# Conditioning product, scaled tokens and first values in four stages of two contraction tiles

## What was changed

The product with `w_ada` is cut by columns into four stages. Stage s holds the shift and scale columns of contraction tiles 2s and 2s+1, 512 columns in all. VectorE accumulates k = 0 to 3 of each stage, TensorE adds k = 4 to 7 directly as columns, with 128x128 pieces of `w_ada` as the stationary operand and one moving column. After each stage `a_mix` is formed for its two contraction tiles, their tokens are scaled and their values are made. The loads of the value weights are interleaved with the stages. Squares of the tokens start as each token tile lands; two of four token tiles are scaled on VectorE. All low parts of the value weights are made by GpSimd. The transposes of the second token half go behind the values of tile 2 and of tile 3, and the first projection waits for 13 low parts in place of 16. SBUF places move with the stages.

```diff
@@ -131,8 +131,11 @@
     w_hl = [at(f"w_{s}", W0 + (1 + i) * 8 * KB, [P, 2, KD, P], F32R) for i, s in enumerate(("hi", "lo"))]
 
     CS = 72 * KB + 8 * KD * WV
-    wada = at("wada", H0, [P, 4, KD, NT])
-    ada_acc = at("ada_acc", R0 + CS + 8 * KB, [P, 2, NT])
+    QW = 2 * P
+    wada_s01 = at("wada_s01", R0, [P, 2, KD, 2 * QW])
+    wada_s23 = [at(f"wada_s{2 + i}", H0 + i * 32 * KB, [P, KD, S]) for i in range(2)]
+    wada = [wada_s01[:, 0], wada_s01[:, 1], wada_s23[0][:, :, NT:S], wada_s23[1][:, :, NT:S]]
+    ada_acc = at("ada_acc", R0 + CS, [P, 2, 2 * QW])
     posi = at("posi", R0 + CS + 4 * KB, [P, S], I32)
     ang = at("ang", R0 + 24 * KB, [P, S])
     turns = at("turns", R0 + 28 * KB, [P, S])
...
@@ -303,16 +305,14 @@
     chunks += [(13, 0), (13, 1), (14, 0), (14, 1)]
     last_chunk = {n: max(j for j, c in enumerate(chunks) if c[0] == n) for n in range(15)}
 
-    WV_DVE = (2, 3, 4, 5, 6, 7)
     AHEAD = 1
 
-    ADA_PIECES = (2, 2, 2, 4)
-    ADA_ORDER = (0, 2, 1, 3)
-    ADA_DVE = ((0, 0, 4), (2, 0, 4), (1, 0, 6), (3, 0, KD))
-    N_COLS = 1
-    ROW_BANK = (6, 7, 5)
-    N_ACC = len(ADA_DVE)
-    N_WV_AHEAD = 1
+    ADA_PE = 4
+    ADA_PIECES = [((0, ADA_PE), (ADA_PE, KD)) if s == 1 else ((0, ADA_PE), (ADA_PE, 6), (6, KD)) for s in range(4)]
+    N_STAGE = 4
+    N_COLS = N_STAGE
+    N_ACC = N_STAGE
+    N_XN = 4
 
     def va_bank(t):
         return 7 if t % 2 == 0 else 4
@@ -379,6 +379,8 @@
 
     def h_bank(g):
 
+        if g < KD:
+            return g % 3
         return 2 + g % 2 if 2 * KD <= g < 3 * KD else g % 4
 
     def y_bank(t):
...
@@ -480,8 +482,8 @@
             return ctx.enter_context(nc.semaphore(name))
 
         par_in, bc_in = sem("par_in"), sem("bc_in")
-        x_in = [sem("x_in0"), sem("x_in1")]
-        ada_in = [[sem(f"ada_in{j}{i}") for i in range(ADA_PIECES[j])] for j in range(4)]
+        x_in = [sem(f"x_in{t}") for t in range(4)]
+        ada_in = [[sem(f"ada_in{s}{i}") for i in range(len(ADA_PIECES[s]))] for s in range(N_STAGE)]
         ada2_in = [sem("ada2_in0"), sem("ada2_in1")]
         tile_in = [sem(f"tile_in{k}") for k in range(LRING)]
         w_in_s = [sem("w_in_s0"), sem("w_in_s1")]
@@ -490,12 +492,11 @@
         prow_ready, pcols_ok = sem("prow_ready"), sem("pcols_ok")
         ada_used, ada_taken, acc_ready = sem("ada_used"), sem("ada_taken"), sem("acc_ready")
         ada_prod = sem("ada_prod")
-        row_ready, row_ok = sem("row_ready"), sem("row_ok")
         xt_ready, h_hi, h_tmp, h_lo = sem("xt_ready"), sem("h_hi"), sem("h_tmp"), sem("h_lo")
         ssq_ok, var_ok, rms_ok, rstd_ok, xn_ok = (sem("ssq_ok"), sem("var_ok"), sem("rms_ok"), sem("rstd_ok"),
                                                   sem("xn_ok"))
         reduced, tables = sem("reduced"), sem("tables")
-        wv_hi_ok, wv_split, wv_split_d = sem("wv_hi_ok"), sem("wv_split"), sem("wv_split_d")
+        wv_hi_ok, wv_split = sem("wv_hi_ok"), sem("wv_split")
         v_ready, v_hi_ok, v_taken = sem("v_ready"), sem("v_hi_ok"), sem("v_taken")
         ln_args, ln_parts, nlf_ok = sem("ln_args"), sem("ln_parts"), sem("nlf_ok")
         cum_ready, cum_taken, cum_out = sem("cum_ready"), sem("cum_taken"), sem("cum_out")
@@ -551,22 +552,28 @@
         @block.sync
         def _(sp):
 
-            for t in range(4):
-                sp.dma_start(xin[:, t, :], x_v[t]).then_inc(x_in[0], 16)
-            for j in ADA_ORDER:
-                size = KD // ADA_PIECES[j]
-                for i in range(ADA_PIECES[j]):
-                    ks = slice(size * i, size * (i + 1))
-                    sp.dma_start(wada[:, j, ks], w_ada_v[:, ks, j * NT:(j + 1) * NT]).then_inc(ada_in[j][i], 16)
-            for k in range(KD):
+            def load_stage(s):
+                for i, (k0, k1) in enumerate(ADA_PIECES[s]):
+                    for half in range(2):
+                        c0 = half * D + s * QW
+                        sp.dma_start(wada[s][:, k0:k1, half * QW:(half + 1) * QW], w_ada_v[:, k0:k1, c0:c0 + QW])\
+                            .then_inc(ada_in[s][i], 16)
+
+            def load_wv(k):
                 sp.dma_start(wvraw[:, k, 0:VB_W + B_H], w_in_v[:, k, C_VB:C_VB + VB_W + B_H]).then_inc(tile_in[k], 16)
                 sp.dma_start(wvraw[:, k, VB_W + B_H:WV], w_in_v[:, k, C_VA:C_VA + VA_W]).then_inc(tile_in[k], 16)
-            for t in range(4, 8):
-                sp.dma_start(xin[:, t, :], x_v[t]).then_inc(x_in[1], 16)
-
-
-            sp.wait_ge(wv_split, KD - len(WV_DVE))
-            sp.wait_ge(wv_split_d, len(WV_DVE))
+
+            for t in range(4):
+                sp.dma_start(xin[:, t, :], x_v[t]).then_inc(x_in[t], 16)
+            for s in range(N_STAGE):
+                load_stage(s)
+                load_wv(2 * s)
+                load_wv(2 * s + 1)
+            for t in range(4, NTOK):
+                sp.dma_start(xin[:, t, :], x_v[t]).then_inc(tile_in[KD + t - 4], 16)
+
+
+            sp.wait_ge(wv_split, KD)
             def load_unit(n):
                 if n >= 2:
                     sp.wait_ge(w_split, n - 1)
@@ -811,8 +818,6 @@
 
 
             for k in range(KD):
-                if k in WV_DVE:
-                    continue
                 pool.wait_ge(wv_hi_ok, k + 1)
                 pool.tensor_tensor(wv_hl[1][:, k], wvraw[:, k], wv_hl[0][:, k].bitcast(F32), ALU.subtract)\
                     .then_inc(wv_split, 1)
@@ -947,16 +952,18 @@
         @block.scalar
         def _(act):
 
+            def square(t):
+                act.wait_ge(x_in[t] if t < 4 else tile_in[KD + t - 4], 16)
+                if t > 0:
+                    act.wait_ge(ssq_ok, t)
+                nc.scalar.activation(junk[:, :], xin[:, t], ACT.Square, accum_out=ssq[:, t:t + 1]).then_inc(ssq_ok, 1)
+
             def norm_rows(half):
-                act.wait_ge(x_in[half], 64)
-                for t in range(4 * half, 4 * half + 4):
-                    nc.scalar.activation(junk[:, :], xin[:, t], ACT.Square, accum_out=ssq[:, t:t + 1]).then_inc(ssq_ok, 1)
-                    act.wait_ge(ssq_ok, t + 1)
                 act.wait_ge(var_ok, half + 1)
                 nc.scalar.activation(rms[:, 4 * half:4 * half + 4], var[:, 4 * half:4 * half + 4], ACT.Sqrt)\
                     .then_inc(rms_ok, 1)
                 act.wait_ge(rstd_ok, half + 1)
-                for t in range(4 * half, 4 * half + (2 if half else 4)):
+                for t in (4 * half, 4 * half + 1):
                     ins = nc.scalar.activation(xin[:, t], xin[:, t], ACT.Copy, scale=rstd[:, t:t + 1])
                 ins.then_inc(xn_ok, 1)
 
@@ -990,24 +997,24 @@
                 act.wait_ge(tile_in[k], 32)
                 nc.scalar.activation(wv_hl[0][:, k], wvraw[:, k], ACT.Copy).then_inc(wv_hi_ok, 1)
 
+            for t in range(4):
+                square(t)
             norm_rows(0)
-            for i in range(3):
-                act.wait_ge(row_ready, i + 1)
-                nc.scalar.activation(adarow[:, i], PS[0:1, ROW_BANK[i]], ACT.Copy).then_inc(row_ok, 1)
-            for k in range(N_WV_AHEAD):
-                wv_hi_part(k)
-            act.wait_ge(ada_taken, 1)
-            for g in range(KD):
-                h_hi_part(g, a_mix, adac)
-                if g + N_WV_AHEAD < KD:
-                    wv_hi_part(g + N_WV_AHEAD)
-            norm_rows(1)
+            for s in range(N_STAGE):
+                for k in (2 * s, 2 * s + 1):
+                    wv_hi_part(k)
+                    act.wait_ge(ada_taken, s + 1)
+                    h_hi_part(k, a_mix, adac)
+            for t in (4, 5, 6):
+                square(t)
             v_hi_part(0)
             v_hi_part(1)
-            for t in range(2):
-                for g in range(KD + 4 * t, KD + 4 * t + 4):
-                    h_hi_part(g, a_mix, adac)
-                v_hi_part(t + 2)
+            square(7)
+            norm_rows(1)
+            v_hi_part(2)
+            for g in range(KD, 2 * KD):
+                h_hi_part(g, a_mix, adac)
+            v_hi_part(3)
             act.wait_ge(const_ok, 1)
             act.wait_ge(reduced, 2)
             nc.scalar.activation(cs[:, 0], cs[:, 0], ACT.Sin).then_inc(tables, 1)
@@ -1352,31 +1359,34 @@
             nc.vector.tensor_copy(pcols[:, :], PS[:, 5, 0:88]).then_inc(pcols_ok, 1)
             dve.wait_ge(pcols_ok, 1)
 
-            norm_var(0)
-            for nth, (j, k0, k1) in enumerate(ADA_DVE):
-                size = KD // ADA_PIECES[j]
-                if nth >= 2:
-                    dve.wait_ge(row_ready, nth - 1)
-                acc = ada_acc[:, nth % 2]
-                for k in range(k0, k1):
-                    if k % size == 0:
-                        dve.wait_ge(ada_in[j][k // size], 16)
-                    if k == k0:
-                        ins = nc.vector.tensor_scalar(acc, wada[:, j, k], pcols[:, k:k + 1], None, ALU.mult)
+            def scale_rows(half):
+                dve.wait_ge(rstd_ok, half + 1)
+                for t in (4 * half + 2, 4 * half + 3):
```

(192 more changed lines are left out.)

## The program it belongs to

```python
D_MODEL = 1024; SEQ = 1024; BATCH = 1; HEAD_DIM = 64; B_HEADS = 8; A_KV_HEADS = 2; N_ADA = 6
ada = (c @ w_ada[l] + b_ada[l]).reshape(B, N_ADA, D)[:, :, None, :]
shift_m, scale_m, gate_m = ada[:, 0], ada[:, 1], ada[:, 2]
...
h = rms_norm(x, g_pre_mix[l]) * (1.0 + scale_m) + shift_m
proj = h @ w_in[l]
qa, ka, va, qb, kb, vb, f_logit, gate_logit = jnp.split(proj, IN_OFFSETS, axis=-1)
...
```

## Baseline

| | us |
|---|---|
| time, median of 3 runs | 1429.51 |
| lowest and highest | 1428.08, 1429.93 |
| the profiled execution's own time | 1427.62 |
| its span | 1425.9 |

### One profiled run, no edit

The page is one execution under the profiler, slowest core; times in us unless marked ns, Lnnn a source line. Parts: engine busy times, 40 slices in busy tenths (PEclk is TensorE's granted clock), DMA queues, the critical chain, the costliest instruction groups (busy, mean ns, idle before and its releaser), DMA issues.

```text
span 1425.9 us, 19801 instructions
## 1 busy us (share of the span) xinstructions
PE 1396.7 (98%) x6922; PEld 1145.0 (80%) x6922; DVE 986.9 (69%) x1412; ACT 551.0 (39%) x1120; POOL 575.8 (40%) x463
## 2 busy tenths in 40 slices
PE   5999999999999999999999999999999999999998
PEld 2998787777777888888888888888888888888886
DVE  4976798565554666775744896667667766697767
ACT  3711487555552000010433543333333333464443
POOL 1215755233254444333302247776777774100000
PEclk9999999999999999999999999999999999999999
DMA  9500022111322745343342244444334446976773
GB/s 351 153 16 25 15 86 56 52 61 38 111 75 82 177 119 148 114 118 108 104 148 74 75 140 134 140 147 146 123 126 122 131 133 222 312 234 195 249 235 118
DMA packets 174811, 185.69 MB, mean 130 GB/s; under 512 B 15904, under 2 KB 128648, under 8 KB 174096
## 3 DMA queue, kind: packets, MB, share of 16 engines
q1 hardware_dynamic: 168336, 178.87, 40.0%
q10 hardware_dynamic: 6400, 5.83, 1.2%
HBM read 148.98 MB, written 35.69 MB: 130 GB/s over the span
## 4 chain that ended last, share of the span: by engine, by line
PE 91%; DVE 4%; ACT 2%; DMA 1%; issue 1%; SPq 1%; DVEq 0%; ACTq 0%
PE PS L1973 69%; PE PS L2113 10%; PE PS L2194 2%; PE PS L2167 2%; PE PS L2221 2%; PE PS L2222 2%; DMA wada<-in_w_ada_dram 1%; PE PS L1986 1%; PE PS L2150 1%; PE PS L2186 1%; DVE ada_acc L1367 1%; DVE rope_b L1440 1%; SPq L560 0%; PE PS L2289 0%; PE PS L2171 0%
## 5 line engine op out<-in xcount | busy, mean ns | idle before, releaser
L920 POOL TENSOR_TENSOR ws_lo<-s_tmp,ws_hi 128x512 fp32r<-128x512 f32 x76 | 117.6, 1548 | 84.0 <-ACT ws_hi L1217 84.0
L1528 DVE TENSOR_TENSOR pt_lo<-PS,pt_hi 128x512 fp32r<-128x512 f32 (+3 forms) x128 | 74.2, 580 | 78.6 <-ACT pt_hi L1053 78.3
L1973 PE MATMUL PS<-T_hi,ws_hi 128*128 128x512 f32 x320 | 124.5, 389 | 0.0
L1973 PE MATMUL PS<-T_lo,ws_hi 128*128 128x512 f32 x320 | 124.5, 389 | 0.0
L1973 PE MATMUL PS<-T_hi,ws_lo 128*128 128x512 f32 x320 | 124.5, 389 | 0.0
L1973 PE MATMUL PS<-db_hi,da_hi 128*128 128x512 f32 x308 | 119.8, 389 | 0.0
L1973 PE MATMUL PS<-db_lo,da_hi 128*128 128x512 f32 x308 | 119.8, 389 | 0.0
L1973 PE MATMUL PS<-db_hi,da_lo 128*128 128x512 f32 x308 | 119.8, 389 | 0.0
L829 POOL CAST w_hi<-wraw 128x1024 fp32r<-128x1024 f32 x39 | 43.0, 1102 | 184.7 <-PE PS L1973 113.2
L1973 PE MATMUL PS<-act_hi,w_hi 128*128 128x512 f32 x288 | 113.3, 393 | 0.0
L1973 PE MATMUL PS<-act_hi,w_lo 128*128 128x512 f32 x288 | 112.1, 389 | 0.0
(11 more groups left out here) (331 smaller groups left out, 3706.2 us busy)
## 6 DMA issues: line engine op xcount, KB each, us to landing
dn_raw<-ff_dram SPq DMA_DIRECT2D x66, 256.0 KB, 4.3
adaraw<-in_w_ada_dram SPq DMA_DIRECT2D x32, 512.0 KB, 4.1
wraw<-in_w_in_dram SPq DMA_DIRECT2D x25, 512.0 KB
wraw<-in_w_ffn_in_dram SPq DMA_DIRECT2D x24, 512.0 KB, 4.9
ff_dram<-sl SPq DMA_DIRECT2D x22, 512.0 KB, 6.3
w2t<-in_w_ffn_out_dram SPq DMA_DIRECT2D x22, 512.0 KB, 6.7
w2sum_dram<-w2s SPq DMA_DIRECT2D x11, 1024.0 KB, 5.8
dn_raw<-w2sum_dram SPq DMA_DIRECT2D x44, 256.0 KB, 4.5
```

The costliest lines, as they stand in the source:

```text
L920: pool.tensor_tensor(ws_hl[i][1][:, :, :], left(par, i), ws_hl[i][0][:, :, :].bitcast(F32), ALU.subtract)\
L1528: nc.vector.tensor_tensor(pt_hl[gp % 3][1][:, 0:n], PS[:, 4 + gp % 2, 0:n], pt_hl[gp % 3][0][:, 0:n].bitcast(F32), ALU.subtract).then_inc( ...
L1973: ins = nc.tensor.matmul(out_ap, lhs[a], rhs[b], start=first and i == 0, stop=last and i == 2)
```

## Expected

TensorE was taken as the bound from the first projection at 73.15 us, so only that start moves: 1.4 us for later first values, 1.5 for a stall, about 1 for the clock, roughly 4 us slower, 1433.5 us, range 1427 to 1439.

## Measured

Slower: a run takes 1.1% more time than it did.

| | before | after |
|---|---|---|
| time, median us | 1429.12 | 1444.28 |
| lowest and highest | 1428.08, 1429.93 | 1441.67, 1445.37 |
| span of the profiled execution | 1425.9 | 1441.7 |
| TensorE, matmul busy | 1396.7 | 1411.6 |
| TensorE, weight load busy | 1145.0 | 1171.2 |

The kernel became slower by 15.2 us; the ratio is 1.0106, with a 95% interval of 1.0093 to 1.0119. The first projection starts 15.6 us later, so the prologue holds all of it.

What follows compares the result with a forecast made beforehand.

Steps and rivals of the forecast that it cites:

- the clock's term: Prologue: four one-column stretches and waits may lower TensorE's clock, costing another 1 to 3 us; about 1 us entered the sum.
- the 96 matmuls of the first values: Prologue, TensorE: the values of the first two token tiles were to cost 14.3 us.
- The share of work on TensorE: Prologue: TensorE's added matmuls eat the overlap, so the first values end near 56.5 us against 55.1, 1.4 us later.
- The term for the product itself: Conditioning product on TensorE: 16 one-column matmuls and 4 closing ones a stage, some 5.1 us each, 20.5 us in all.
- the hand-overs to ScalarE and VectorE: Stage 0: finished columns pass ScalarE and VectorE in 2.6 us, of which two transpose groups hide 1.0.
- 1.5 us of stall before the values of token tile 2: Second half of the prologue: these values need tile 0's bank emptied, an estimated 1.5 us for copies and subtractions.
- The other side: Prologue: long one-column runs overlap better and loads set the pace; first values end near 50, about 1426 us; faster 0.18.

## Looking back

### Why the prediction was wrong

The measured time is 1444.3 us where 1433.5 us (1427 to 1439) was forecast. The direction was right, slower, but the loss was 15.2 us where about 4 us had been summed up.

**The main cause.** The change makes TensorE's share of the conditioning product in matmuls with a single moving column. During these stretches or at their end the granted clock of TensorE falls to 0.50, the 1.2 GHz level, and the values that follow start at that rate: a group of twelve takes 3.4 us where it takes 1.8 us. With the moving operand widened to 128 equal columns and the order of all work kept, the mean granted clock from 32 to 64 us went from 0.77 to 1.00, the start of the first projection from 88.8 to 81.7 us and the time from 1444.3 to 1436.2 us. So 7 to 8 us of the 15.2 us are the clock. This is a lower bound, as the edit itself made the bias 0.74 us longer in each of stages 1 to 3.

**The step that failed** is the clock's term. It stood at about 1 us in the sum and measured 7 to 8 us. The prediction named the mechanism, from a stretch before the change where the clock was 0.50 for 3 us, and put "1 to 3 us" for all four stretches. Three microseconds at half rate are some 1.5 us lost, so that one row, taken four times, already gives 6 us; no reason was given for less. In the kernel after, the product and closing sums of a stage are 40 records, and at least a whole group of values behind them runs at half rate: 58 of the 96 matmuls of the first values step by 0.27 us, the others by 0.15, some 21 us in all where 14.3 us had been summed up. In stage 0 the low rate lasts through the first group (3.61 us). Why the one stretch before the change was milder is not shown; it had two runs of only 8 such records ahead of it, and waits.

The Trainium skill, "TensorE: Matmul & The Clock Gate", section "What's actually happening", says that the throttled state is the default and that activity releases it. The traces agree: with one column TensorE is shown busy from 32 to 64 us without a gap and is at 0.77 on average; with 128 columns in the same number of matmuls it is at 1.00. A busy TensorE in the profile is thus not yet one that keeps its clock.

**The share of work on TensorE: right in kind, too small in effect.** The prediction said that the overlap would be eaten by TensorE itself and that the first values would end 1.4 us later than before. With 128-column operands and the old order of tokens 4 to 7, so without the clock's loss, they end at 61.9 us, still 7 us later than before. The term for the product itself was good in that kernel: 20.5 us forecast for four stages with their closing sums, and 20.6 us measured. (In the changed kernel itself, at its lower clock, they took 23.4 us. By the row that it cites, 1.07 us for four matmuls, twenty a stage would have been 5.35 us and not 5.1.) That it came out is in part luck, as two errors cancel: at full clock a stage takes 4.5 us, but stage 0's 16 matmuls took 6.2 us where some 4 us had been taken, since TensorE starts at the low rate. What the sum had too small were the hand-overs to ScalarE and VectorE: they stopped TensorE in all four stages, 3.9 us in sum, where 1.6 us in stage 0 had been counted. Another 2.2 us of that kernel's delay are the wider bias, which the changed kernel does not have.

With TensorE's 16 matmuls a stage left out of the 128-column kernel, the time fell from 1436.2 to 1425.8 us, 2.7 us below the kernel before (ratio 0.9981, interval 0.9971 to 0.9990). That kernel leaves out half of the product, so it is a price and not a gain: the share costs 10.4 us on the path.

**The second half of the prologue.** The prediction had 1.5 us of stall before the values of token tile 2, for its bank. In the trace that stall is 0.2 us; token tile 0 is finished 1.2 us ahead of tile 1, so its copies run beside tile 1's last matmuls. There were two others instead: 0.8 us for the scaled tokens 4 to 7, and 1.0 us ahead of the first projection, as the last transposes now stand right before it. With the old order restored and the norm of these tokens done before stage 3, the second half went from 20.2 to 17.9 us. The time went to 1441.1 us, 3.15 us less, of which 2.3 us show in the start of the first projection. The term's size was nearly right, its place was not. The first of the two stalls may be GpSimd's as much as the order's: beside its splits of the projection weights, VectorE's variance and scaling of these tokens took 6.1 us, and 1.6 us where the norm had been moved ahead of stage 3. The two were not separated.

**Data, and the way to a faster time.** The other side had been that loads would set the pace, with the first values done near 50 us and 1426 us in all. Its number is what the kernel without TensorE's share gave (51.1 us and 1425.8 us), but by luck: there VectorE's accumulation and the hand-overs around it set the 7.6 us of a stage, not the loads. The staging does make the overlap that it offers; the half of the product that was put on TensorE takes away more than that.

**What stays open.** The clock (8.1 us) and the share (10.4 us) were taken out one after the other and add up to 18.4 us, which is the loss of 15.2 us and the 2.7 us that the kernel without the share gained on the kernel before, but for 0.6 us between the reference runs; taken out in the other order each could have another size. The 3.15 us of the second half are not a step of this series. Nor was a kernel tried that keeps the whole product in rows of 512 columns within the stages. At full clock the two forms cost TensorE nearly the same: four contraction tiles of 512 outputs took 3.60 us in rows before the change, and about 1 us more to turn them into columns, against 3.57 us in columns after it. And before the change the clock rose within the first row product, at 19.8 us, and stayed at 1.00 until 36.9 us, past the last of them. But it is not shown that a staged kernel that makes the whole product beats the one before.

### What to carry to other kernels

Count a matrix-vector product on TensorE by its form: one moving column against 128x128 stationary pieces costs as much as 128 columns do (0.11 us a record here), fills the engine in the profile, and takes the clock from what follows. When a row of the trace shows what one such stretch costs, multiply it by the number of stretches before rounding it down. Before moving such work onto the engine that bounds the kernel, ask what that engine could do in this time before. And when several stages are overlapped, look at what stands between two stages in each engine's order: one norm whose last tokens came at 49 us cost all of a gain of 10 us.

### What was not expected of the hardware

The rate and the granted clock disagree at the start. In the kernel after, from 16 to 32 us the granted clock is shown as 1.00, but values step by 0.27 us, as they do later at 0.50 (0.15 at 1.00), and 32 one-column records take 6.98 us against 3.57. In the 128-column kernel the low rate ends within stage 0: its transposes take 0.44 us where they took 0.96, and the first values 2.03 us against 3.61. The trace's first entry on the clock lies at 32.4 us in the kernel after and at 22.2 us in the 128-column kernel, just where the steps shorten; ahead of its first entry the view shows 1.00. The Trainium skill, "TensorE: Matmul & The Clock Gate", section "Seeing it yourself", warns that clock events in a trace can be unreliable; here the steps between records were the better witness.

VectorE slows while GpSimd works. The timeline of the kernel after, VectorE at stage 0 (GpSimd idle) and stage 1, and GpSimd beside it; then the variance of token tiles 4 to 7, four numbers a partition, and GpSimd beside that (start us, us, engine, operation):

```profile
15.18 2.33 DVE L1375 SCALAR_TENSOR_TENSOR ada_acc<-wada_s,pcols,ada_acc 128x512 f32<-128x512 f32 x3
29.43 3.51 DVE L1375 SCALAR_TENSOR_TENSOR ada_acc<-wada_s,pcols,ada_acc 128x512 f32<-128x512 f32 x3
27.54 3.27 POOL L822 TENSOR_TENSOR wv_lo<-wvraw,wv_hi 128x648 fp32r<-128x648 f32 x2 [6.58 <-ACT wv_hi L998]
70.29 2.30 DVE L1351 TENSOR_SCALAR var<-ssq 128x4 f32<-128x4 f32 x1 [0.34 <-ACT junk L959]
70.17 2.39 POOL L836 TENSOR_TENSOR w_lo<-wraw,w_hi 128x1024 fp32r<-128x1024 f32 x1
```

In the kernel that has the norm of these tokens ahead of stage 3, where GpSimd is idle, the variance takes 0.17 us; here it took 2.30 us and ended with GpSimd's instruction. The Trainium skill, "GPSIMD Engine Reference", section "1. Specifications", lists GpSimd's SBUF interfaces as shared with VectorE, with contention for VectorE's instructions that have two inputs in SBUF or run in a two-port mode. The accumulation has two such inputs, and its rows agree; the variance has one, and no row shows the mode that it ran in. The change moved all low parts of the value weights to GpSimd, beside VectorE's accumulations; what that alone costs was not measured.
